# Moving one table ahead of another on VectorE, and re-ordering what waits for them, in an eight-core decoder block

## The chip, the cores and the metric

The kernel runs as one program on the eight cores of one Trainium2 chip. Each core computes 64 of the 512 tokens of the output and reads what it needs of the inputs itself; the cores do not talk to each other. The metric is device time in microseconds, from the start to the end of the slowest core.

## The reference

One layer of a hybrid decoder block, float32, on x of 512 tokens by 1024 channels:

```
h = rmsnorm(x, g_mix);  q, k, v, u, gate_a, gate_s = split(h @ w_in)
attn = diff_attention(q, k, v, rel_bias, lam)   # 8 heads; softmax of two maps, p0 - lam * p1, causal, T5 bias
y    = s5_ssm(u, ...)                           # 32 groups of 64 complex states: s = lam * s + B u;  y = C s + D u
z    = gelu(y) @ w_glu;  ssm = z_val * sigmoid(z_gate)
x    = x + (sigmoid(gate_a) * attn + sigmoid(gate_s) * ssm) @ w_out
x    = x + square(relu(rmsnorm(x, g_mlp) @ w1)) @ w2
out  = rmsnorm(x, g_final)
```

The state space branch is computed from tables of powers of its eigenvalues: one table, `lam_t`, has all powers up to 128 of each eigenvalue, real and imaginary; the other, `E1`, called the frame, has powers up to 64 of its phase alone.

## The kernel before, in words

**Weights in units.** All weight matrices are cut into units of 128 by 1024 floats, 512 KB each, which SyncE loads in one fixed order. The first 36 go through a ring `raw` of eight buffers. All later ones ("late" units) go to places in SBUF that earlier work has left: the table `late` lists the places, `LATE_ORDER` their order, and `load_unit` (L359) has, for each place, what SyncE waits for before it may write there. The places in `E1` wait for `states_done`, those in `lam_t` for the readout (`y_mm`), those in the ring for the use of the unit that lay there. SyncE issues in program order, so a wait holds back everything behind it.

**Bias rows.** Each head needs its relative-position bias, four transfers of 64 KB from a scratch in HBM (`load_bias`, L408), which SyncE issues at fixed points between the units. GpSimd then adds the causal mask (`mask_bias`, L489), and VectorE adds the result to the scores. The loads of the last head stand in the loop over late units, at index `L_RAW[2]` (L450 to L453).

**Heads.** TensorE goes through eight heads (L1467). In each it multiplies the keys (`keys`, L1309), transposes and combines the previous head's weights (`turn_w`, L1334), takes two units of gates (`own_unit`, L1278), and makes the scores (`scores`, L1322). Between these stand the steps of the state space branch:

- `turn_bb` (L1343, L1347) transposes B and u, which ScalarE copies (`copy_bbT`, `copy_uT`);
- `turn_lam(ri)` (L1359) transposes the real or imaginary half of `lam_t` through four PSUM banks, which ScalarE copies to `lam_T` (`copy_lam`, L642); the two halves use the same banks;
- `drive` (L1371) multiplies `lam_T` by u of all windows, and `own_drive` (L1384) the core's own 64 tokens, through the same banks, after VectorE has read the drive (`read_drive`, L1017);
- `readout` (L1396) in head 6 multiplies the states by the spread C, `cbd`.

The last head's `turn_w(7)` stands behind the first two GLU units (L1496).

**VectorE** works down one list: preparation, the spread of C into `cbd` (L884, `c_spread`), both tables grown together by doubling in `grow_tables` (L935), then for each head `pre(h)` (score plus bias, row maximum, L899) and `post(h)` (the `combine` matrix, L912), with the steps of the state space branch after them. `pre(h)` waits for the scores and for the masked bias. ScalarE takes the exponentials between `pre` and `post` (`exps`, L587). GpSimd does the masking adds and, after those of heads 6 and 7, splits of x (`split_xh`, L502).

Of the kernel before, what the change touches and what calls it, by code (L numbers as in the profile page):

```python
# [26 lines left out]
P = 128  # L27
SEQ, D_MODEL = 512, 1024
OWN = SEQ // CORES
# [10 lines left out]
UT = SSM_WIDTH // P  # L40
# [61 lines left out]
def build(nc, x, units, ssm_rates, ssm_bc, cols_of, sub_gain, lambdas, rel_bias, onehot, key_mask, g_final, out):  # L102
# [71 lines left out]
    late = []  # L174

    def late_places(name, places, offset):
# [9 lines left out]
    xh_p = [xh[:, 2 * (j % 2):2 * (j % 2) + 2, 512 * (j // 2):512 * (j // 2) + 512] for j in range(4)]  # L186
    late = (free_p + bbd_p + tmp_p + xhi_p + bbT_p + bb_p + decay_p + raw_p[0:2] + e1_p + raw_p[2:3] + lam_p + cbd_p + raw_p[3:]
            + qd_p + pk_p + bias_p + xh_p + whi_p + zt_p)
    LATE = len(late)
    L_BBD, L_TMP, L_XHI, L_BBT, L_BB, L_DECAY, L_E1, L_LAM, L_CBD = 9, 10, 11, 13, 14, 15, 18, 21, 25  # L190
    L_RAW = (16, 17, 20, 26, 27, 28, 29, 30)
    L_QD, L_BIAS, L_XH, L_WHI, L_ZT = 31, 33, 34, 38, 40
# [5 lines left out]
    junk = sb("junk", [P, 1024], offset=at["wT"])  # L198
    pw = sb("pw", [P, 8, 2, 2, PAIRS], offset=at["Pm"])
    b_nat = sb("b_nat", [P, 2, PAIRS, SSM_GROUP], offset=at["u_sb"] + 2048)  # L200
    bt = sb("bt", [P, 4, PAIRS, SSM_GROUP], offset=at["u_sb"] + 4096)
    c_nat = sb("c_nat", [P, 2, PAIRS, SSM_GROUP], offset=at["u_own"])
    junk2 = sb("junk2", [P, 1024], offset=at["wT"] + 4096)
# [46 lines left out]
    u_copied = sem("u_copied"); u_zeroed = sem("u_zeroed"); tables_seeded = sem("tables_seeded"); spread_zeroed = sem("spread_zeroed")  # L250
    bb_done = sem("bb_done"); bb_spread = sem("bb_spread"); c_spread = sem("c_spread"); lam_built = sem("lam_built")
    decay_set = sem("decay_set")
# [80 lines left out]
    def _(sp):  # L333
# [84 lines left out]
        for u in range(U_LATE):  # L418
            load_unit(u)
            if u == 1:  # L420
                load_rows()
            if u == 3:
                load_bc()
            if u == 5:
                load_lambdas()
            if u == 11:
                load_masks()
            if u == K_UNIT[3] + 1:
                load_x_own()
            if u == K_UNIT[0] + 2:  # L430
                load_bias(0)
            if u == K_UNIT[1] + 2:
                load_bias(1)
            if u - K_UNIT[3] in range(0, 3 * 5, 3):
                load_bias((u - K_UNIT[3]) // 3 + 2)
            if u in range(U_SLOT, U_SLOT + L_BBD):
                load_unit(U_LATE + u - U_SLOT)
            if u == K_UNIT[3]:
                load_unit(U_LATE + L_BBD)
                load_unit(U_LATE + L_TMP)  # L440
            if u == K_UNIT[4] + 1:
                for n in range(L_XHI, L_BBT):
                    load_unit(U_LATE + n)
            if u == K_UNIT[5] + 1:
                load_unit(U_LATE + L_BBT)
            if u == K_UNIT[6]:
                load_unit(U_LATE + L_BB)
            if u == K_UNIT[7]:
                load_unit(U_LATE + L_DECAY)
# [62 lines left out]
    def _(act):  # L512
# [59 lines left out]
        def drain_gate(n):  # L572

            g = G_GA + n
            act.wait_ge(unit_used, GROUPS[g][-1] + 1)
            half = slice(256 * (n % 2), 256 * (n % 2) + 256)
            nc.scalar.activation((ga, gs)[n // 2][:, half], ps[:, g % 2, 0:256], ACT.Tanh, scale=0.5).then_inc(drained_act, 1)

# [39 lines left out]
        def copy_u():  # L618

            act.wait_ge(bb_done, 2)  # L620
            act.wait_ge(c_spread, 4)
            nc.scalar.activation(u_own[:, :], ps[0:OWN, B_SSM, :], COPY).then_inc(u_copied, 1)
            nc.scalar.activation(u_sb[OWN:P, 0, :], ps[OWN:P, B_SSM, :], COPY).then_inc(u_copied, 1)
            for w in range(1, WINDOWS):
                nc.scalar.activation(u_sb[:, w, :], ps[:, B_SSM + w, :], COPY).then_inc(u_copied, 1)
# [23 lines left out]
        for u in range(U_LATE):  # L649
# [21 lines left out]
            if u in K_UNIT:  # L671
                h = K_UNIT.index(u)
                copy_k(h)
                if h == 0:
                    copy_bbT()
                    copy_uT()
                if h == 1:
                    copy_lam(1)
                if 0 < h <= FIRST:
# [5 lines left out]
                elif h in (2, 4, 6):  # L685
                    drain_gate(h // 2 - 1)
            if u == K_UNIT[0] + 2:
                copy_lam(0)
            if u in (K_UNIT[3] + 1, K_UNIT[4] + 1):
                for t in range(2):  # L690
                    split_xh(2 * ((u - K_UNIT[3]) // 3) + t)
# [70 lines left out]
    def _(dve):  # L762
# [117 lines left out]
        dve.wait_ge(spread_zeroed, 2)  # L880
        for ri in range(2):
            for g2 in range(2):
                rows, c = slice(64 * g2, 64 * g2 + 64), slice(16 * g2, 16 * g2 + 16)
                TS(cbd[rows, ri, :, c], c_nat[rows, ri, :, :], (1.0, -1.0)[ri], None, ALU.mult).then_inc(c_spread, 1)  # L884
        dve.wait_ge(bb_done, 2)
# [49 lines left out]
        def grow_tables(l):  # L935
# [9 lines left out]
            link(TT(w[3], t_im[:, :, known], p_re, ALU.mult))  # L945
            if 2 * n <= OWN:
                e = [t[:, 512:512 + PAIRS * n].rearrange("p (b q t) -> p b q t", q=4, t=n) for t in temps]
                a_re, a_im = (pw[:, l, ri, 1, :].rearrange(by_block, b=UT).unsqueeze(3).to_broadcast([P, UT, 4, n])
                              for ri in range(2))
                e_re, e_im = (E1[:, ri, :, :].rearrange("p (q b) t -> p b q t", b=UT) for ri in range(2))  # L950
                link(TT(e[0], e_re[:, :, :, 0:n], a_re, ALU.mult))
                link(TT(e[1], e_im[:, :, :, 0:n], a_im, ALU.mult))
                link(TT(e[2], e_re[:, :, :, 0:n], a_im, ALU.mult))
                link(TT(e[3], e_im[:, :, :, 0:n], a_re, ALU.mult))
            square_powers(l) if 2 * n < WIN else settle()
            link(TT(t_re[:, :, new], w[0], w[1], ALU.subtract))
            link(TT(t_im[:, :, new], w[2], w[3], ALU.add))
            if 2 * n <= OWN:
                link(TT(e_re[:, :, :, n:2 * n], e[0], e[1], ALU.subtract))
                link(TT(e_im[:, :, :, n:2 * n], e[2], e[3], ALU.add))  # L960
            settle()
# [41 lines left out]
        pre(0)  # L1003
        post(0)

        t4 = [rt[:, k, :] for k in range(4)]
# [210 lines left out]
    def _(pe):  # L1217
# [249 lines left out]
        for h in range(N_HEADS):  # L1467
# [3 lines left out]
            if h == 0:  # L1471
                turn_group(G_Q + 1)
                turn_bb()
            elif h == 1:
                turn_lam(1)
            elif h == 6:
                readout()
            own_unit(K_UNIT[h] + 1, h_own_rows, None)
            if h == N_HEADS - 1:
                scores(h)  # L1480
            own_unit(K_UNIT[h] + 2, h_own_rows, None)
            if h == 0:
                turn_lam(0)
            elif h == 1:
                drive()
            elif h == 2:
                own_drive()
            if h < N_HEADS - 1:
                scores(h)


# [123 lines left out]
```

## Time and profile before

| | us |
|---|---|
| median of 3 runs | 267.06 (266.58 to 268.11) |
| the profiled execution's own time | 268.79 |
| its span on the slowest core, 6 | 267.0 |
| spans of all cores | 263.9 to 267.0 |
| TensorE busy, core 6 | 258.9 |
| VectorE, ScalarE, GpSimd busy | 120.0, 62.0, 31.2 |

The span is from the first to the last instruction of a core in one profiled execution. In rows of a timeline the columns are start, duration (both us), engine, line, operation, what is written from what is read, and in brackets how long the engine stood idle just before and what released it. In rows of the chain they are start, duration and what ran. Rows of stretches give the length, each engine's busy time with its count, the granted TensorE clock (1.00 is full), the share of time that the DMA engines were busy, and GB/s. Rows of DMA issues end with the time from issue to landing in us. PE is TensorE, DVE VectorE, ACT ScalarE, POOL GpSimd, SP SyncE. A VectorE instruction's duration can overlap the next one's by a tenth of a microsecond.

### The profile page before, as it was taken

The numbers are of one execution on the slowest core, as the hardware profiler recorded it, in microseconds if no ns is written. First come the engines' busy times: TensorE is split into PE (matmuls) and PEld (weight loads), VectorE is DVE, ScalarE is ACT, GpSimd is POOL, SyncE is SP. The second block draws the span as 40 slices with busy tenths as digits, with TensorE's granted clock in tenths as the row PEclk, the third lists the DMA queues.
The fourth block names the chain that finished last, engine by engine and source line by source line (L and its number), as shares of the span: only waits on it lengthen the run. The fifth ranks groups of instructions, "written<-read, shape, count | busy, mean of one in ns | idle before, by whom it ended". The sixth has DMA issues, their size and how long they took to land.

```text
span 267.0 us, 4213 instructions; the slowest of 8 cores (263.9 to 267.0 us)
## 1 busy us (share of the span) xinstructions
PE 258.9 (97%) x1636; PEld 148.8 (56%) x1636; DVE 120.0 (45%) x310; ACT 62.0 (23%) x131; POOL 31.2 (12%) x39
## 2 busy tenths in 40 slices
PE   7999999999999999999999999999899999999992
PEld 7954344447485655455465567788636556533330
DVE  0667999994104989889553231111212211210002
ACT  2473021226141113131182233211311011000002
POOL 7000000030101011317151001410000000000000
PEclk9999999999999999999999889999999999999999
DMA  5799999489999998878769979962999999999961
GB/s 144 228 261 276 240 307 344 119 277 303 325 322 297 271 339 251 240 205 248 251 212 327 339 250 304 330 232 56 300 311 330 347 336 348 347 299 321 317 199 39
DMA packets 22603, 72.02 MB, mean 270 GB/s; under 512 B 3096, under 2 KB 3352, under 8 KB 22584
## 3 DMA queue, kind: packets, MB, share of 16 engines
q1 hardware_dynamic: 21952, 70.94, 84.2%
q10 hardware_dynamic: 632, 0.82, 1.3%
q8 instruction: 13, 0.21, 0.3%
q14 instruction: 6, 0.05, 0.1%
HBM read 70.83 MB, written 0.92 MB: 269 GB/s over the span
## 4 chain that ended last, share of the span: by engine, by line
PE 91%; DMA 5%; ACT 1%; DVE 0%; issue 0%; SPq 0%
PE ps L1278 23%; PE ps L1309 21%; PE ps L1449 13%; PE ps L1253 8%; DMA xh<-x 3%; PE ps L1322 3%; PE ps L1221 3%; PE ps L1223 3%; PE ps L1222 3%; PE ps L1334 3%; PE ps L1256 3%; PE ps L1432 2%; DMA raw<-units 2%; PE ps L1287 1%; PE ps L1371 1%; PE ps L1359 1%
## 5 line engine op out<-in xcount | busy, mean ns | idle before, releaser
L1309 PE MATMUL ps<-hT,raw 128*128 128x512 f32 x128 | 56.5, 594 | 0.0
L1309 PEld LDWEIGHTS ps<-hT,raw 128*128 128x128 f32 x128 | 24.2, 190 | 30.5 <-issue 30.5
L489 POOL TENSOR_TENSOR bias<-bias,mask 128x512 f32<-128x512 f32 x8 | 13.5, 1690 | 114.3 <-DMA bias<-frow_dram 114.3
L1278 PE MATMUL ps<-raw,hT 128*64 128x256 f32 x192 | 24.0, 391 | 0.0
L1253 PE MATMUL ps<-raw,hT 128*128 128x512 f32 x48 | 21.7, 601 | 0.0
L1278 PEld LDWEIGHTS ps<-raw,hT 128*64 128x64 f32 x192 | 12.7, 138 | 8.7 <-issue 3.0
L1253 PEld LDWEIGHTS ps<-raw,hT 128*128 128x128 f32 x48 | 8.8, 190 | 12.8 <-issue 12.0
L502 POOL TENSOR_TENSOR xh_lo<-xh,xh_hi 128x512 fp32r<-128x512 f32 x8 | 12.6, 1582 | 28.4 <-ACT xh_hi L610 28.4
L1228 PE MATMUL ps<-ident 128*128 128x128 f32 x82 | 12.8, 321 | 1.8 <-POOL ident L476 1.8
L899 DVE CUSTOM_DVE_ANT_0 Pm<-ps,bias 128x512 f32<-128x512 f32 x8 | 5.5, 690 | 19.2 <-PE ps L1322 19.2
L1198 DVE SCALAR_TENSOR_TENSOR fr<-ps,x_rs 128x256 f32<-128x256 f32 x8 | 3.4, 425 | 23.8 <-PE ps L1287 23.8
L583 ACT ACTIVATE kT<-ps 128x512 f32<-128x512 f32 x8 | 4.8, 598 | 39.4 <-PE ps L1309 39.4
L1228 PEld LDWEIGHTS ps<-ident 128*128 128x128 f32 x82 | 11.8, 170 | 2.6 <-POOL ident L476 1.8
L1221 PE MATMUL ps<-wT_hi,xh_hi 128*128 128x512 f32 x32 | 13.0, 406 | 0.0
L1223 PE MATMUL ps<-wT_hi,xh_lo 128*128 128x512 f32 x32 | 12.5, 390 | 0.0
L1222 PE MATMUL ps<-wT_lo,xh_hi 128*128 128x512 f32 x32 | 12.5, 389 | 0.0
L1209 DVE TENSOR_TENSOR result<-ps,gfin 128x512 f32<-128x512 f32 x1 | 0.7, 693 | 25.7 <-ACT x_sq L752 25.7
L1161 DVE TENSOR_SCALAR ZT<-ps,cols 128x512 f32<-128x512 f32 x4 | 3.0, 750 | 20.1 <-PE ps L1223 20.1
L587 ACT ACTIVATE Pm<-Pm,mx 128x512 f32<-128x512 f32 x8 | 5.8, 724 | 26.0 <-DVE mx L903 26.0
L1334 PEld LDWEIGHTS ps<-combine,Pm 128*128 128x128 f32 x64 | 8.7, 199 | 3.9 <-issue 3.9
L554 ACT ACTIVATE tmp<-ps 128x256 f32<-128x256 f32 x10 | 3.8, 386 | 29.9 <-PE ps L1278 25.8
L1322 PE MATMUL ps<-kT,q_diag 128*128 128x512 f32 x16 | 9.1, 652 | 0.0
(304 smaller groups left out, 402.2 us busy)
## 6 DMA issues: line engine op xcount, KB each, us to landing
raw<-units SPq DMA_DIRECT2D x36, 512.0 KB, 9.2
late_free<-units SPq DMA_DIRECT2D x26, 512.0 KB, 12.8
late_raw<-units SPq DMA_DIRECT2D x16, 512.0 KB, 11.8
late_lam<-units SPq DMA_DIRECT2D x8, 512.0 KB, 11.5
xh<-units SPq DMA_DIRECT2D x6, 512.0 KB, 6.6
xh<-x SPq DMA_DIRECT2D x4, 512.0 KB, 8.4
bias<-frow_dram SPq DMA_DIRECT2D x32, 64.0 KB, 4.1
late_xhi<-units SPq DMA_DIRECT2D x4, 512.0 KB, 11.4
```

Source lines behind the costliest of these rows:

```text
L489: nc.gpsimd.tensor_tensor(bias[:, h % 2, :], bias[:, h % 2, :], mask[:, :], ALU.add).then_inc(bias_masked, 1)
L502: TT(xh_lo[:, :, c], xh[:, :, c], xh_hi[:, k % 4, :, :].bitcast(F32), ALU.subtract).then_inc(xh_lo_done, 1)
L1221: MM(dst, a_hi, b_hi, start=start, stop=False)
L1222: MM(dst, a_hi, b_lo, start=False, stop=False)
L1223: return MM(dst, a_lo, b_hi, start=False, stop=stop)
L1228: nc.tensor.transpose(ps[:, 1, P * t:P * t + P], ident[:, :], ident[:, :])
L1253: mm = MM(ps[:, B_SSM + t, :], hT[:, k, WIN * t - OWN:WIN * t + OWN], w_in, start=(k == 0), stop=(k == KT - 1))
L1278: mm = MM(ps[OWN * e:OWN * e + OWN, group_bank(g), 0:256].rearrange("p (n v) -> p n v", v=P), rows[:, k, :], columns[:, :, e, :], start=(i ...
L1309: mm = MM(ps[:, B_K, :], raw_of(u)[:, k // 4, c], hT[:, k, :], start=(k == 0), stop=(k == KT - 1))
L1322: MM(ps[:, B_ATT, :], q_diag[:, h, :], kT[:, :], start=True, stop=True).then_inc(score_ready, 1)
L1334: mm = MM(turned_w(h)[:, t, :], Pm[:, P * t:P * t + P], combine[:, :], start=True, stop=True)
L1449: mm = MM(ps[OWN * e:OWN * e + OWN, B_MLP, :], rows[:, k, :], raw_of(u)[:, e, :], start=False, stop=stop, tile_position=(0, OWN * e), skip ...
```

## The change

- `grow_tables` grows `lam_t` alone. The frame `E1` is grown by a new function `grow_frame`, six levels of six instructions in the scratch `rt`, which lies over `lam_t`; VectorE runs it behind `post(0)`, when both halves of `lam_t` have been transposed (`lam_turned`).
- The four instructions that spread C into `cbd` stand behind the frame. ScalarE's `copy_u` does not wait for them any more; the first gate drain, which overwrites C's new place in `ga`, does.
- The powers `pw` lie over `x_own`, not over `Pm`; the load of `x_own` waits for the frame (`frame_built`) and is issued three units later.
- TensorE's order: `turn_lam(0)` stands between the two gate units of head 0, `turn_lam(1)` behind that head's scores; `drive` and `own_drive` stand behind `turn_w` of heads 1 and 2, ahead of the gate units. ScalarE copies both halves behind head 0's first gate unit.
- SyncE issues the loads into the places in `lam_T`, `bbT`, `Bb` and `decay` one unit sooner, and the two places in `E1` stand ahead of the first two ring places in `late`. With that `L_RAW[2]` is 25, where it was 20.

```
-    late = (free_p + bbd_p + tmp_p + xhi_p + bbT_p + bb_p + decay_p + raw_p[0:2] + e1_p + raw_p[2:3] + lam_p + cbd_p + raw_p[3:]
+    late = (free_p + bbd_p + tmp_p + xhi_p + bbT_p + bb_p + decay_p + e1_p + raw_p[0:2] + lam_p + cbd_p + raw_p[2:]
             + qd_p + pk_p + bias_p + xh_p + whi_p + zt_p)
-    L_BBD, L_TMP, L_XHI, L_BBT, L_BB, L_DECAY, L_E1, L_LAM, L_CBD = 9, 10, 11, 13, 14, 15, 18, 21, 25
-    L_RAW = (16, 17, 20, 26, 27, 28, 29, 30)
+    L_BBD, L_TMP, L_XHI, L_BBT, L_BB, L_DECAY, L_E1, L_LAM, L_CBD = 9, 10, 11, 13, 14, 15, 16, 20, 24
+    L_RAW = (18, 19, 25, 26, 27, 28, 29, 30)
...
-    pw = sb("pw", [P, 8, 2, 2, PAIRS], offset=at["Pm"])
+    pw = sb("pw", [P, 8, 2, 2, PAIRS], offset=at["x_own"])
...
-    c_nat = sb("c_nat", [P, 2, PAIRS, SSM_GROUP], offset=at["u_own"])
+    c_nat = sb("c_nat", [P, 2, PAIRS, SSM_GROUP], offset=at["ga"])
...
-            if u == K_UNIT[3] + 1:
+            if u == K_UNIT[4] + 1:
+                sp.wait_ge(frame_built, 1)
                 load_x_own()
...
-            if u == K_UNIT[4] + 1:
+            if u == K_UNIT[4]:
                 for n in range(L_XHI, L_BBT):
                     load_unit(U_LATE + n)
-            if u == K_UNIT[5] + 1:
+            if u == K_UNIT[5]:
                 load_unit(U_LATE + L_BBT)
-            if u == K_UNIT[6]:
+            if u == K_UNIT[5] + 2:
                 load_unit(U_LATE + L_BB)
-            if u == K_UNIT[7]:
+            if u == K_UNIT[6] + 2:
                 load_unit(U_LATE + L_DECAY)
         for n in range(L_DECAY + 1, L_RAW[2]):
             load_unit(U_LATE + n)
...
+            if n == 0:
+                act.wait_ge(c_spread, 4)
             nc.scalar.activation((ga, gs)[n // 2][:, half], ps[:, g % 2, 0:256], ACT.Tanh, scale=0.5).then_inc(drained_act, 1)
...
-                if h == 1:
-                    copy_lam(1)
...
-            if u == K_UNIT[0] + 2:
+            if u == K_UNIT[0] + 1:
                 copy_lam(0)
+                copy_lam(1)
...
+        def grow_frame(l):
+
+            n = 1 << l
+            e = [rt[:, j, 0:PAIRS * n].rearrange("p (b q t) -> p b q t", q=4, t=n) for j in range(4)]
+            a_re, a_im = (pw[:, l, ri, 1, :].rearrange(by_block, b=UT).unsqueeze(3).to_broadcast([P, UT, 4, n]) for ri in range(2))
+            e_re, e_im = (E1[:, ri, :, :].rearrange("p (q b) t -> p b q t", b=UT) for ri in range(2))
+            link(TT(e[0], e_re[:, :, :, 0:n], a_re, ALU.mult))
+            link(TT(e[1], e_im[:, :, :, 0:n], a_im, ALU.mult))
+            link(TT(e[2], e_re[:, :, :, 0:n], a_im, ALU.mult))
+            link(TT(e[3], e_im[:, :, :, 0:n], a_re, ALU.mult))
+            settle()
+            link(TT(e_re[:, :, :, n:2 * n], e[0], e[1], ALU.subtract))
+            link(TT(e_im[:, :, :, n:2 * n], e[2], e[3], ALU.add))
             settle()
...
         pre(0)
         post(0)
+        dve.wait_ge(lam_turned, 2 * UT)
+        for l in range(OWN.bit_length() - 1):
+            grow_frame(l)
+        nc.vector.sem_inc(frame_built, 1)
+        for ri in range(2):
+            for g2 in range(2):
+                rows, c = slice(64 * g2, 64 * g2 + 64), slice(16 * g2, 16 * g2 + 16)
+                TS(cbd[rows, ri, :, c], c_nat[rows, ri, :, :], (1.0, -1.0)[ri], None, ALU.mult).then_inc(c_spread, 1)
...
             elif h == 1:
-                turn_lam(1)
+                drive()
+            elif h == 2:
+                own_drive()
             elif h == 6:
                 readout()
             own_unit(K_UNIT[h] + 1, h_own_rows, None)
+            if h == 0:
+                turn_lam(0)
             if h == N_HEADS - 1:
                 scores(h)
             own_unit(K_UNIT[h] + 2, h_own_rows, None)
-            if h == 0:
-                turn_lam(0)
-            elif h == 1:
-                drive()
-            elif h == 2:
-                own_drive()
             if h < N_HEADS - 1:
                 scores(h)
+            if h == 0:
+                turn_lam(1)
```

## Rows read from the trace of the kernel before

**Rows 1.** List of cores: span and mean granted clock.

```profile
core 1: 265.6 us, clock 0.992
...
core 4: 264.0 us, clock 0.999
...
core 6: 267.0 us, clock 0.989
```

**Rows 2.** Waits of TensorE, core 6: total, times, longest; the first of four.

```profile
PE ps L1228 <- POOL ident L476: 1.8, 1, 1.8
```

**Rows 3.** Chain of work, core 6, heads 0, 2 and 7.

```profile
62.08 1.88 PE ps L1278 x16
63.96 1.90 PE ps L1359 x16
65.86 0.86 PE ps L1322 x2
...
89.71 0.84 PE ps L1334 x8
...
152.91 1.22 PE ps L1334 x8
```

**Rows 4.** Chain of work, core 1, head 7 and the turn behind it.

```profile
146.78 1.01 PE ps L1278 x8
147.79 1.05 PE ps L1322 x2
...
151.59 1.03 PE ps L1334 x8
```

**Rows 5.** Timeline of ScalarE, core 6, head 0.

```profile
62.27 0.39 ACT L634 ACTIVATE uT<-ps 128x256 f32<-128x256 f32 x1
...
64.58 2.07 ACT L642 ACTIVATE lam_T<-ps 128x512 f32<-128x512 f32 x4 [1.28 <-PE ps L1359]
```

**Rows 6.** Stretch 31.0 to 52.4, core 6: VectorE's instructions on the frame alone.

```profile
31.00:52.40 21.40, 9.80 (x36) 1.00 0.86 274
```

**Rows 7.** Stretch 27.6 to 29.0, core 6: VectorE's instructions on cbd alone.

```profile
27.60:29.00 1.40, 1.15 (x4) 1.00 0.39 88
```

**Rows 8.** Timeline of VectorE, core 6, head 1.

```profile
82.88 0.69 DVE L899 CUSTOM_DVE_ANT_0 Pm<-ps,bias 128x512 f32<-128x512 f32 x1 [13.89 <-PE ps L1322]
...
84.85 0.25 DVE L912 TENSOR_SCALAR combine<-lam_ident,sums 128x64 f32<-128x64 f32 x1
85.02 4.61 DVE L1017 TENSOR_TENSOR rt<-ps,win_w 128x1024 f32<-128x1024 f32 x4
```

**Rows 9.** Timeline of GpSimd, core 4, a masking add.

```profile
84.34 1.27 POOL L489 TENSOR_TENSOR bias<-bias,mask 128x512 f32<-128x512 f32 x1 [12.27 <-DMA bias<-frow_dram]
```

**Rows 10.** Timeline of VectorE, core 4, at the same time.

```profile
84.40 1.26 DVE L912 TENSOR_SCALAR combine<-lam_ident,sums 128x64 f32<-128x64 f32 x1
```

**Rows 11.** Timeline of SyncE, core 6: issues of head 7's bias and later.

```profile
130.04 1.84 SPq L416 DMA_DIRECT2D bias<-frow_dram  x4
...
136.23 2.66 SPq L406 DMA_DIRECT2D late_lam<-units  x4
138.93 1.19 SPq L406 DMA_DIRECT2D late_cbd<-units  x1
```

**Rows 12.** DMA issues from 138.0 to 139.9 on cores 6, 0 and 1.

```profile
late_cbd<-units SPq DMA_DIRECT2D x1, 512.0 KB, 10.4
...
late_cbd<-units SPq DMA_DIRECT2D x1, 512.0 KB, 7.3
...
late_cbd<-units SPq DMA_DIRECT2D x1, 512.0 KB, 11.7
```

**Rows 13.** Timeline of SyncE, core 1: the load into cbd.

```profile
138.41 1.59 SPq L406 DMA_DIRECT2D late_cbd<-units  x1
```

**Rows 14.** Stretch 140.0 to 142.5, core 6: engines, clock, DMA share, GB/s.

```profile
140.00:142.50 2.50, 2.50 (x7) 1.11 (x6) 1.55 (x6) 1.20 (x3) 0.99 (x1) 1.00 0.97 339
```

**Rows 15.** Timeline of GpSimd, core 6: the splits behind the last masking add.

```profile
138.04 2.95 POOL L502 TENSOR_TENSOR xh_lo<-xh,xh_hi 128x512 fp32r<-128x512 f32 x2
```

More of the change, by code:

```diff
@@ L250, in build @@
     u_copied = sem("u_copied"); u_zeroed = sem("u_zeroed"); tables_seeded = sem("tables_seeded"); spread_zeroed = sem("spread_zeroed")
-    bb_done = sem("bb_done"); bb_spread = sem("bb_spread"); c_spread = sem("c_spread"); lam_built = sem("lam_built")
+    bb_done = sem("bb_done"); bb_spread = sem("bb_spread"); c_spread = sem("c_spread"); lam_built = sem("lam_built"); frame_built = sem("frame_built")
     decay_set = sem("decay_set")
@@ L620, in copy_u @@
             act.wait_ge(bb_done, 2)
-            act.wait_ge(c_spread, 4)
             nc.scalar.activation(u_own[:, :], ps[0:OWN, B_SSM, :], COPY).then_inc(u_copied, 1)
@@ L880, in _ @@
         dve.wait_ge(spread_zeroed, 2)
[L881 to L884, printed above, removed]
         dve.wait_ge(bb_done, 2)
@@ L945, in grow_tables @@
             link(TT(w[3], t_im[:, :, known], p_re, ALU.mult))
[L946 to L954, printed above, removed]
             square_powers(l) if 2 * n < WIN else settle()
@@ L957, in grow_tables @@
             link(TT(t_im[:, :, new], w[2], w[3], ALU.add))
-            if 2 * n <= OWN:
-                link(TT(e_re[:, :, :, n:2 * n], e[0], e[1], ALU.subtract))
-                link(TT(e_im[:, :, :, n:2 * n], e[2], e[3], ALU.add))
+            settle()
[8 more added lines that the diff above has]
+            link(TT(e[3], e_im[:, :, :, 0:n], a_re, ALU.mult))
+            settle()
+            link(TT(e_re[:, :, :, n:2 * n], e[0], e[1], ALU.subtract))
+            link(TT(e_im[:, :, :, n:2 * n], e[2], e[3], ALU.add))
             settle()
```

## The prediction

> **What bounds the kernel now.** I read the list of cores first: cores 4 and 6 run the same program in 264.0 and 267.0 us, at mean granted clocks of 0.999 and 0.989 [rows 1]. So up to 3.0 us of the slowest core's time depends on which core loses clock, and not on order. TensorE's list of waits comes next: it has four entries, of which the longest is 1.8 us at the very start [rows 2]. Last, the chain of work in heads 0 to 2 and 7: its pieces are TensorE's own, and each begins where the one before it ends [rows 3, 4]. Here the reader is to see that nothing in the stage that the edit rearranges releases TensorE late. Putting VectorE's work elsewhere can therefore give TensorE nothing back; it can only cost, by a worse order on TensorE or by a new wait.
>
> **TensorE's own order.** Each projection of a head's weight units comes in two units that take 1.88 us together [rows 3]. Alone, one unit takes 1.01 [rows 4], so two separated units take 2.02: the real half of the lambda table, put between them, costs 0.14. The scores of head 0 follow transposes now and take 0.86 [rows 3]; behind a unit of half-array products, as in head 7, scores take 1.05 [rows 4]: 0.19 more. The transposes of the real half keep 1.90 [rows 3], since they stand behind a unit before and after. The two drives change places with the projections and keep their neighbours' kinds, so I take them at nothing; from 0 to 0.2 us either way, a changeover's price, is open. Sum +0.33 (0 to 0.5).
>
> **What the early turn waits for.** The real half of the table now has one unit of cover instead of two. On core 6 it would start at 62.08 + 1.01 = 63.09. It waits for uT's copy, which ends at 62.27 + 0.39 = 62.66 [rows 5], and for the table itself, which VectorE ends some 11 us earlier than before: the frame's 36 instructions (9.80 us) [rows 6] and the four spreads of C (1.15 us) [rows 7] now stand behind it. Cost nothing; without uT's copy in time, at most its 0.39 us. The imaginary half stands behind scores(0) and waits for the four copies of the first, 2.07 us [rows 5], done by about 65.9, before scores(0) ends at 67.05. ScalarE's second four copies end near 69.8, and head 0's exponentials now queue behind them; combine is ready near 71.3 (69.8, plus the 2.14 us from reading scores to combine in head 1, 82.88 to 85.02, less the 0.69 of the reading itself [rows 8]), while keys of head 1 hold TensorE past 75. Nothing.
>
> **The frame behind the first softmax.** It starts near 71.3 and takes 9.80, so the frame ends at 81.1 and C's spreads at 82.3. VectorE was idle for 13.89 us here [rows 8], which is what hides it: the scores of head 1 come at 82.88 + 0.33 = 83.2, so 0.9 us is left. If that is used up, head 1's softmax and the read of the drive come late. The read ends at 85.02 + 4.61 = 89.63, and the own drive, now directly behind turn_w(1), starts at 89.71 + 0.84 = 90.55 [rows 3, 8]; another 0.9 us. So 1.8 us of delay are free, and each further one costs TensorE one. What could delay it is GpSimd's masking add: on core 4 such an add ran from 84.34 for 1.27 us [rows 9], and VectorE's combine beside it took 1.26 [rows 10] where core 6's took 0.25 [rows 8]. One or two adds can fall into the frame: 1.0 to 2.0 us, all but 0.2 of it free. The Trainium skill ("SBUF — State Buffer", "SBUF: two separate sides") speaks against such a move: VectorE instructions with two SBUF inputs and GpSimd lock the same port pair, and the later one stands for the whole of the other's instruction. By that, an estimate, two adds would block for up to 2.5 us and the sum would grow by 0.7; core 4's row agrees in kind. I take nothing, the one add being the likelier; the range's end is 0.2.
>
> **SyncE's queue: places opened sooner.** The loads into lam_T, bbT, Bb and decay stand one unit earlier. An opened place is worth something only if TensorE waits for weights, and it does not [rows 2]; the waits that now come sooner in the queue hold back the units behind them by a few microseconds at most, which the same absence of waits hides. Nothing either way; if a unit came late it would show as TensorE idle before a key or a gate unit. x_own waits for the frame, but stands behind the bias loads of head 3, which wait for head 1's score read (82.88 + 0.69 + 0.33 = 83.9 [rows 8]), after the frame's 81. Nothing.
>
> **SyncE's queue: the last head's bias rows.** This is the step that costs. The four bias loads of head 7 are issued at index L_RAW[2], and that index moves from 20 to 25. They stood behind the two loads into the frame's places and went out at 130.04 to 131.88. Now they stand behind those, two ring places, four lam places and the cbd place. The lam loads wait for the readout and start at 136.23; the cbd issue ends at 138.93 + 1.19 = 140.12 [rows 11]. With +0.33, the bias rows go out from 140.5 to 142.3, ten microseconds later, behind 2.6 MB.
>
> The cbd load landed 10.4 us after issue on core 6, 7.3 on core 0 and 11.7 on core 1 [rows 12]. That is 149.3 on core 6 and, with core 1's issue at 138.41 [rows 13], 150.1 there. Another 0.26 MB at 339 GB/s [rows 14] is 0.8 us. One unit of 0.52 MB no longer stands ahead (raw's third place, now behind), which takes off 0 to 1.5; I take half. With the shift of 0.33 the rows land at 149.7 on core 6 and 150.4 on core 1. Then come the masking add, 1.27 [rows 9], and from reading scores to combine 2.14 [rows 8]: 153.1 and 153.8. TensorE reaches turn_w(7) at 152.91 + 0.33 = 153.24 on core 6 and 151.59 + 0.33 = 151.92 on core 1 [rows 3, 4]. So core 6 has no wait and core 1 waits 1.9. GpSimd follows the mask at once with two splits, 2.95 us [rows 15], which used to end before; they overlap the combine, and one blocked combine costs up to 1.0 [rows 10]: I take 0.6. So core 6 waits 0.5 and core 1 waits 2.5. On a core whose load lands in 7.3 the wait is nothing. Bounds: 0, and 0.75 + 1.9 + 1.0 = 3.7 on core 1 if no unit is taken off. Behind turn_w(7) stand the rest of the GLU units, and on ScalarE the split of head 7, so the whole wait passes to the end.
>
> **The sum.** Core 6: 267.0 + 0.33 + 0.5 = 267.8. Core 1: 265.6 + 0.33 + 2.5 = 268.4, now the slowest, and on another execution any core may carry both the lost clock and the wait, for which I add 0.2: span +1.6. The profiled execution took 268.79 us, 1.73 above the median of 267.06; it would take 270.4, and the median 267.06 + 1.6 = 268.7.
>
> **The rivals.**
> *The rows land in time.* Every core behaves as core 0 (7.3 us) or the rows pass the units. For it: a quarter of a megabyte is little, and landing times differ by 4.4 us between cores. Against it: the stretch moves 339 GB/s and has no room. The time is 267.06 + 0.33 = 267.4. Beside it, the Trainium skill ("DMA: Bandwidth & Descriptors", "Queues, rings and completion order") says that a queue's transfers need not complete in the order of issue, since each engine has its own ring; by that the rows could be complete ahead of the slowest part of cbd. No row of before shows it.
> *The frame comes late.* Past 1.8 us the own drive waits: two blocked adds and 0.8 us more would give 267.06 + 0.33 + 1.0 = 268.4 if the bias rows are hidden. For it: 36 instructions in a gap of 13.89. Against: the count above.
> *Faster.* Core 6 is 3.0 us behind core 4 for lost clock, core 1 is 1.6 behind [rows 1]. If the new order keeps the clock whole on cores 6 and 7 (turn_w(7) alone is 1.22 against core 1's 1.03 [rows 3, 4]), core 1 leads: 267.06 - 1.4 + 0.33 = 266.0; if on all cores, 267.06 - 2.6 + 0.33 = 264.8. It decides when the slowest core gains more than 1.7 and no wait above 0.5 arises. Against it: the order of head 7, where it happens, stays as it was.
>
> **How the numbers follow.** A run of this kernel tells about 0.5% (1.3 us) from no change: under 265.7 is faster, over 268.4 slower. Chances: bias rows late 0.55 (its own range 267.7 to 270.8, 0.45 of it above 268.4), rows in time 0.31, frame late 0.09 (half above), faster 0.05. So slower 0.50, same 0.45, faster 0.05. The predicted time is 268.7. The range from 266.6 to 270.6 leaves out most of the fast case and the top of the late one (3.7 + 0.33 on a core that has also lost clock).
>
> **What the next profile would show.** Right: bias loads of head 7 issued past 140; GpSimd's eighth masking add at 148 or later instead of before the splits at 138.04 [rows 15]; VectorE's last score read released by GpSimd, not TensorE; an idle TensorE before turn_w(7); scores(0) at 1.05. The frame on VectorE from 71 to 81, and the own drive not released by VectorE. Wrong: the eighth add ending before scores(7), or TensorE idle in front of the own drive, or the loss in another stage.

## The result and the profile after

The changed kernel takes 272.4 us (median of 4 runs, 271.85 to 273.32) where the kernel before took 267.29 beside it: a ratio of 1.0194 (95% interval 1.0150 to 1.0237), about 5.1 us slower. The sign was the forecast's likeliest, the size was not: 268.7 was predicted, and 272.4 lies above the range's end of 270.6. (Two kernels below, those with ten unread transposes and with the turn moved alone, fell mostly into a disturbed state with one die's clock lowered; their times are those of the two runs and the one run that did not.)

The profiled execution took 272.75 us. Its list of cores (span, mean granted clock) already shows that this is no common shift: the spans of before lay between 263.9 and 267.0, and now three cores are at 264.8 to 266.1 and five at 267.8 to 271.0.

```profile
core 3: 264.8 us, clock 0.999
...
core 7: 271.0 us, clock 0.992
```

TensorE's list of waits on core 7 (total, times, longest) has a new first entry, which answers to [rows 2]: 3.1 us, once. L1342 is the line of `turn_w` now, and the wait is that of head 7.

```profile
PE ps L1342 <- DVE combine L909: 3.1, 1, 3.1
```

The chain of work of core 7 through heads 0 to 2 (start, duration, what) answers to [rows 3]. L1317 is now the keys, L1330 the scores.

```profile
54.73 7.06 PE ps L1317 x16
...
67.20 1.06 PE ps L1330 x2
...
84.38 6.87 PE ps L1317 x16
```

The same rows on core 6 before:

```profile
53.54 7.06 PE ps L1309 x16
...
82.84 6.87 PE ps L1309 x16
```

From the keys of head 0 to those of head 2 it is 84.38 - 54.73 = 29.65 us; before it was 82.84 - 53.54 = 29.30. There is no wait in these heads.

VectorE's timeline on core 7, heads 0 and 1, answers to [rows 6, 8]: the frame runs from 71.89 to 83.22, C's spreads follow, and head 1's score read comes 0.26 us after the scores end at 84.38.

```profile
71.89 0.17 DVE L954 TENSOR_TENSOR rt<-E,pw 128x16 f32<-128x16 f32 x1
...
76.05 0.42 DVE L954 TENSOR_TENSOR rt<-E,pw 128x256 f32<-128x256 f32 x1
76.39 1.49 DVE L955 TENSOR_TENSOR rt<-E,pw 128x256 f32<-128x256 f32 x1
...
82.53 0.69 DVE L960 TENSOR_TENSOR E<-rt 128x512 f32<-128x512 f32 x1
83.36 1.25 DVE L1012 TENSOR_SCALAR cbd<-c_nat 64x256 f32<-64x256 f32 x4
84.64 0.69 DVE L896 CUSTOM_DVE_ANT_0 Pm<-ps,bias 128x512 f32<-128x512 f32 x1
```

SyncE's timeline on core 7, where [rows 11] had the bias issues at 130.04: they now come last.

```profile
137.77 2.92 SPq L406 DMA_DIRECT2D late_lam<-units  x4
140.73 0.96 SPq L406 DMA_DIRECT2D late_cbd<-units  x1
141.73 1.84 SPq L416 DMA_DIRECT2D bias<-frow_dram  x4
```

The chain of core 7 in head 7 goes from those issues to TensorE. This is the new wait, step by step.

```profile
143.13 9.19 DMA bias<-frow_dram
...
152.39 1.28 POOL bias L490
...
153.78 0.69 DVE Pm L896
...
154.70 0.82 ACT Pm L590 x2
...
155.75 0.41 DVE combine L909
...
156.20 1.10 PE ps L1342 x8
157.31 7.02 PE ps L1286 x48
```

The last line is the part that no step had foreseen. Six GLU units (48 products) take 7.02 us here; on core 0 before they took 5.33:

```profile
151.94 5.33 PE ps L1278 x48
```

The table of stretches says why (length, busy time and count of PE, PEld, DVE, ACT and POOL, granted clock, DMA share, GB/s). On core 7, which stood idle for 3.1 us, the granted clock falls to 0.50, the lower of TensorE's two levels (1.2 against 2.4 GHz):

```profile
154.00:156.00 2.00, 0.00 (x0) 0.00 (x0) 1.05 (x5) 1.08 (x3) 2.00 (x2) 1.00 0.95 301
156.00:158.00 2.00, 1.80 (x12) 1.44 (x14) 0.39 (x2) 0.66 (x2) 0.10 (x1) 0.84 1.05 309
158.00:160.00 2.00, 2.00 (x12) 1.20 (x10) 0.95 (x3) 0.00 (x1) 0.00 (x0) 0.50 0.87 281
```

Core 6, which stood idle for 1.1 us, keeps 1.00:

```profile
154.00:156.00 2.00, 2.00 (x19) 1.35 (x20) 1.18 (x3) 0.66 (x2) 0.00 (x0) 1.00 1.02 281
```

By core, the wait at `turn_w(7)` and the time of the 48 products behind it, as the timeline groups them (5.40 us where the clock stays at 1.00):

| core | 0 | 1 | 2 | 3 | 4 | 5 | 6 | 7 |
|---|---|---|---|---|---|---|---|---|
| wait, us | 1.1 | 2.7 | 3.1 | 0.7 | 1.9 | 3.3 | 1.1 | 3.1 |
| 48 products, us | 5.40 | 7.09 | 7.09 | 5.40 | 7.09 | 6.97 | 5.40 | 7.09 |

The theory, then: the late bias rows make TensorE idle at `turn_w(7)`, the idle time is followed by a clock at half for some microseconds, and both pass to the end. Rivals: the clock falls for something else in this stretch; or the loss has other parts, in the frame, in the order or in the opened places. The first has ground to stand on: in the profiled execution of before, cores 6 and 7 had a granted clock of 0.81 from about 145 to 160 us, with TensorE busy throughout and no wait.

```profile
156.00:158.00 2.00, 2.00 (x18) 1.27 (x16) 0.42 (x1) 0.00 (x0) 0.00 (x0) 0.81 0.58 154
```

That level is not held on any core of the changed kernel between 144 and 168 us, where the clock is at 1.00 or at 0.50 but for the microsecond of a change.

### The profile page after: what moved, and what is told of

Read it like the earlier page. It is cut to its first block, busy times and chain, and to the rows that moved or that the text cites. A ratio compares the mean times of both kernels' runs of the same rounds, so it can differ in the third digit from the quotient of the medians.

```text
span 271.0 us, 4216 instructions; the slowest of 8 cores (264.8 to 271.0 us)
## 1 busy us (share of the span) xinstructions
PE 258.3 (95%) x1636; PEld 148.1 (55%) x1636; DVE 118.5 (44%) x310; ACT 61.8 (23%) x131; POOL 27.5 (10%) x39
## 4 chain that ended last, share of the span: by engine, by line
PE 84%; DMA 7%; SPq 2%; DVE 2%; ACT 2%; issue 1%; POOL 0%; DVEq 0%; ACTq 0%
PE ps L1286 20%; PE ps L1317 18%; PE ps L1457 12%; PE ps L1261 8%; DMA xh<-x 4%; DMA bias<-frow_dram 3%; PE ps L1229 3%; PE ps L1231 3%; PE ps L1230 3%; PE ps L1264 3%; PE ps L1330 2%; PE ps L1342 2%; PE ps L1440 2%; PE ps L1379 1%; PE ps L1295 1%; SPq L406 1%
## 5 line engine op out<-in xcount | busy, mean ns | idle before, releaser
L1317 PE MATMUL ps<-hT,raw 128*128 128x512 f32 x128 | 56.3, 593 | 0.0
L1317 PEld LDWEIGHTS ps<-hT,raw 128*128 128x128 f32 x128 | 24.2, 190 | 30.0 <-issue 30.0
L490 POOL TENSOR_TENSOR bias<-bias,mask 128x512 f32<-128x512 f32 x8 | 11.3, 1407 | 133.1 <-DMA bias<-frow_dram 133.1
L503 POOL TENSOR_TENSOR xh_lo<-xh,xh_hi 128x512 fp32r<-128x512 f32 x8 | 11.1, 1403 | 17.1 <-ACT xh_hi L613 17.1
L1342 PEld LDWEIGHTS ps<-combine,Pm 128*128 128x128 f32 x64 | 8.3, 191 | 6.9 <-DVE combine L909 3.5
L1342 PE MATMUL ps<-combine,Pm 128*128 128x64 f32 x64 | 8.1, 270 | 3.1 <-DVE combine L909 3.1
```

The source lines that it names most:

```text
L490: nc.gpsimd.tensor_tensor(bias[:, h % 2, :], bias[:, h % 2, :], mask[:, :], ALU.add).then_inc(bias_masked, 1)
L503: TT(xh_lo[:, :, c], xh[:, :, c], xh_hi[:, k % 4, :, :].bitcast(F32), ALU.subtract).then_inc(xh_lo_done, 1)
L1317: mm = MM(ps[:, B_K, :], raw_of(u)[:, k // 4, c], hT[:, k, :], start=(k == 0), stop=(k == KT - 1))
L1342: mm = MM(turned_w(h)[:, t, :], Pm[:, P * t:P * t + P], combine[:, :], start=True, stop=True)
```

## The experiments

### The bias rows alone put back

```
-        for n in range(L_DECAY + 1, L_RAW[2]):
+        for n in range(L_DECAY + 1, L_LAM):
             load_unit(U_LATE + n)
         load_bias(N_HEADS - 1)
-        for n in range(L_RAW[2], N_UNITS - U_LATE):
+        for n in range(L_LAM, N_UNITS - U_LATE):
```

> The changed kernel with one edit: the bias loads of the last head are issued where they stood before, behind the two frame places and the first two ring places, ahead of the lam places. Theory (the late bias rows cost the time, first by TensorE's wait at the last turn_w, then by the clock that falls after it): no wait there, the granted clock whole from 153 to 164 us, and 267.3 + 0.33 = 267.6 us, at most 268.4. Rival 1 (the frame on VectorE or the new order in heads 0 to 2 costs it): the time stays above 270.5 with the last turn_w on time. Rival 2 (the frame places ahead of the ring places starve the weights): above 270.5, with TensorE released by a weight transfer somewhere.

Measured: 267.22 us against 266.83 for the kernel before on the same chip, ratio 1.0020 (1.0010 to 1.0029). Everything else of the change stays in, and the 0.39 us is what that costs. GpSimd's timeline on core 7 shows the last head's masking add back where it is early, ahead of the splits:

```profile
135.52 1.28 POOL L490 TENSOR_TENSOR bias<-bias,mask 128x512 f32<-128x512 f32 x1 [5.70 <-DMA bias<-frow_dram]
136.75 2.51 POOL L503 TENSOR_TENSOR xh_lo<-xh,xh_hi 128x512 fp32r<-128x512 f32 x2
```

No core waits at `turn_w(7)`, and all eight do the 48 products in 5.40. The spans are 264.0 to 265.3. So the frame on VectorE, the opened places and the early turn are hidden in these heads, and the late rows carry 1.74 of the 1.94 per cent, about 4.65 us.

One small wait remains that neither the prediction nor the kernel before has. TensorE's list of waits on core 7 of the changed kernel has two entries in one line where before there was one; the line belongs to `turn_mixed`, which transposes the gated mixture, far behind the heads.

```profile
PE ps L1449 <- DVE ga L1184: 1.0, 2, 0.8
```

Before, it reads 0.8 us, once. The second wait is of 0.2 us, stands on all eight cores of every kernel that holds the whole change, and is absent where the rows or the order alone were moved. On core 0 VectorE stands still ahead of it for 0.27 us, between two instructions of its list that followed each other directly before. No run shows why.

### The bias rows alone made late, in the kernel before

```
-        for n in range(L_DECAY + 1, L_RAW[2]):
+        for n in range(L_DECAY + 1, L_CBD + 1):
             load_unit(U_LATE + n)
         load_bias(N_HEADS - 1)
-        for n in range(L_RAW[2], N_UNITS - U_LATE):
+        for n in range(L_CBD + 1, N_UNITS - U_LATE):
```

> The kernel before with one edit: the bias loads of the last head are issued behind the load into cbd, which is where they stand in the changed kernel. Nothing else of the change is in it. Theory: the whole loss comes with this one move, 267.3 + 5.1 - 0.33 = 272.1 us (271 to 273), with waits of 0.5 to 3.5 us at the last turn_w and the granted clock falling behind the longer ones. Rival (order or frame): 267 to 268.

Measured: 272.63, ratio 1.0198 (1.0143 to 1.0253). This one step, without anything else of the change, makes the whole loss. (The rows stand behind one ring place more here than in the changed kernel.) The waits are 0.2 to 3.4 us. TensorE's list of waits on core 5 begins with

```profile
PE ps L1334 <- DVE combine L912: 3.0, 1, 3.0
```

and the table of stretches of core 5 has the clock at half behind it:

```profile
154.00:156.00 2.00, 1.56 (x8) 1.56 (x8) 0.38 (x1) 0.02 (x1) 0.33 (x1) 0.50 0.87 352
156.00:158.00 2.00, 2.00 (x10) 1.22 (x12) 1.03 (x3) 0.66 (x2) 0.00 (x0) 0.50 0.25 102
```

Core 7 waited nearly as long, 2.8 us, and kept its clock:

```profile
154.00:156.00 2.00, 1.53 (x14) 1.32 (x16) 0.40 (x1) 0.45 (x3) 0.37 (x1) 1.00 0.99 397
156.00:158.00 2.00, 2.00 (x22) 1.35 (x20) 1.61 (x4) 0.28 (x1) 0.00 (x0) 1.00 0.24 96
```

So a longer wait went with a fall more often, but its length alone did not decide it. Of the eight cores four fell (waits 1.8, 3.0, 3.1, 3.4) and four did not (0.2, 0.8, 1.1, 2.8).

### TensorE's new order alone, in the kernel before

The edit is the part of the diff shown above that concerns the heads on TensorE and ScalarE's `copy_lam`; nothing else is changed.

> The kernel before with TensorE's and ScalarE's new order of the lambda turns and the drives alone; VectorE and SyncE as before. Theory: from the keys of head 0 to the keys of head 2 the chain is 0.33 us longer (scores of head 0 at 1.05 instead of 0.86, two separate units at 1.01), no other change: 267.6 us. Rival 1 (the order matters more): above 269. Rival 2 (the order saves time by bringing the drive forward): below 266.

Measured: 267.3, ratio 1.0016 (1.0000 to 1.0032), 0.43 us. The interval reaches down to nothing, but the chain of core 4 shows the cost: from keys to keys it is 83.49 - 53.84 = 29.65, as in the changed kernel. So the order costs 0.35, most of the 0.39 of the first experiment.

### Ten transposes in the wait

```
+FILL = 10
...
             if u == U_GLU + 1:
+                for _ in range(FILL):
+                    nc.tensor.transpose(ps[:, B_K, 0:P], ident[:, :], ident[:, :])
                 turn_w(N_HEADS - 1)
```

> The changed kernel with ten transposes of the identity into an unused PSUM bank ahead of the last turn_w, so that TensorE works for about 1.4 us of the wait. The bias rows stay late. Theory (the fall of the granted clock at 156 to 160 us follows TensorE's idle time ahead of it and costs 1.7 us on the cores that wait longest): the turn comes no later than in the changed kernel, the clock stays whole or falls for less on the cores with waits of 2 to 3.3 us, and the time is 270.5 to 271.0 against 272.4. Rival (the clock falls for another reason, such as load on the chip): the clock falls as it did, and the time stays at 272.4 or rises by up to 1.4 on the cores that wait less.

Measured: 271.83 and 273.9, ratio 1.0228 (1.0175 to 1.0281), so no faster than the changed kernel; the expected time was missed. The fillers take 1.31 us, and the waits left are 0 to 1.9. On six cores the clock stays at 1.00. On two it falls: core 3 after 1.9 us, and core 7 after 1.6, whose timeline shows the products slow down, 20 of them in 3.50 us:

```profile
152.41 1.31 PE L1509 MATMUL ps<-ident 128*128 128x128 f32 x10
155.29 1.60 PE L1343 MATMUL ps<-combine,Pm 128*128 128x64 f32 x8 [1.58 <-DVE combine L910]
156.83 3.50 PE L1287 MATMUL ps<-late_free,yg 128*64 128x256 f32 x20
```

That fits the theory without deciding it; the kernel with 24 of them, below, covers the whole wait.

### The turn four units later

```
-            if u == U_GLU + 1:
+            if u == U_GLU + 5:
                 turn_w(N_HEADS - 1)
```

> The changed kernel, with the turn of the last head's weights four GLU units later on TensorE, behind the sixth unit instead of the second; the bias rows stay as late as the change makes them. Four units are 3.55 us of work that now lies in front of the turn, and the waits there were 0.7 to 3.3 us. Theory (rows late, TensorE idle, and the clock falling because it was idle): no wait above 0.3 us on any core, the clock whole from 150 to 164, the eight GLU units at 0.89 each, time 267.2 to 267.6, which is the kernel before plus the 0.35 of the new order. Rival (the clock falls for what the transfers or the other engines do in this stretch, not for the idle time): the rows still land at 150 to 153, GLU units still slow on four or five cores, time 268.5 to 269.5. Rival (the late mask moves something else behind it, such as GpSimd's splits for z): the wait moves to z's first products and the time stays above 270.

Measured: one undisturbed run of 271.82. The first part of the expectation failed: TensorE no longer waits at the turn, but now ahead of the third GLU unit, for 1.1 to 2.8 us. TensorE's timeline of core 1 names the landing of a weight unit for it:

```profile
150.37 1.90 PE L1286 MATMUL ps<-late_free,yg 128*64 128x256 f32 x16
155.11 1.39 PE L1286 MATMUL ps<-late_free,yg 128*64 128x256 f32 x9 [2.84 <-DMA late_raw<-units]
```

ScalarE's timeline of core 1 shows what it was instead:

```profile
153.93 0.72 ACT L590 ACTIVATE Pm<-Pm,mx 128x512 f32<-128x512 f32 x1 [6.05 <-DVE mx L900]
...
154.65 0.36 ACT L580 ACTIVATE gs<-ps 128x256 f32<-128x256 f32 x1
```

The gate drain ends at 155.01 and the unit starts at 155.11. On all eight cores 0.10 or 0.11 us lie between the two. The third unit writes the PSUM bank that this drain empties, and the drain stands in ScalarE's list behind the exponentials of head 7, which wait for the bias rows. By this the late rows hold TensorE in two places, of which the turn is the first; the last experiment tests it. Cores 1 and 4, idle for 2.8 and 2.1 us, took 5.36 us for the next 32 products; the others, idle for up to 2.0, took 3.67.

### Half of the delay

```
-        for n in range(L_DECAY + 1, L_RAW[2]):
+        for n in range(L_DECAY + 1, L_LAM + 2):
             load_unit(U_LATE + n)
         load_bias(N_HEADS - 1)
-        for n in range(L_RAW[2], N_UNITS - U_LATE):
+        for n in range(L_LAM + 2, N_UNITS - U_LATE):
```

> The changed kernel, with the last head's bias rows issued behind the first two loads into lam_T's places instead of behind all four and the load into cbd: some 2.5 us sooner, near 139, with 1.5 MB fewer ahead. If the landing is set by the bytes ahead in the queue, the rows take about 5 us to land instead of 8, land near 144 to 146, and no core waits: 267.2 to 267.6. If the landing takes 8 us wherever the issue stands in this stretch, they land near 147 to 150, three or four cores wait up to 0.8 us and the clock holds: 267.6 to 268.3.

Measured: 267.38, ratio 1.0018 (1.0007 to 1.0029), as with the rows put back. SyncE's timeline and GpSimd's on core 7 place the issues and the masking add:

```profile
136.82 0.80 SPq L406 DMA_DIRECT2D late_lam<-units  x2
137.67 3.30 SPq L416 DMA_DIRECT2D bias<-frow_dram  x4
```

```profile
145.52 1.27 POOL L490 TENSOR_TENSOR bias<-bias,mask 128x512 f32<-128x512 f32 x1 [15.46 <-DMA bias<-frow_dram]
```

The list of DMA issues gives a median landing of 5.1 us there, against 8.1 in the changed kernel on the same core: with three units fewer ahead the rows go out about 4 us sooner (137.67 against 141.73) and also land 3 us faster. So a landing of 8 us wherever the issue stands is out, and the bytes ahead are the likelier cause; as the issue came earlier too, this run doesn't separate the two. At half of the delay the rows come before the scores, and nothing of their cost is left.

### The two gate units together again

The bias rows stand where they were before, as in the first experiment, and

```
             own_unit(K_UNIT[h] + 1, h_own_rows, None)
-            if h == 0:
-                turn_lam(0)
             if h == N_HEADS - 1:
                 scores(h)
             own_unit(K_UNIT[h] + 2, h_own_rows, None)
+            if h == 0:
+                turn_lam(0)
             if h < N_HEADS - 1:
                 scores(h)
...
-            if u == K_UNIT[0] + 1:
+            if u == K_UNIT[0] + 2:
                 copy_lam(0)
                 copy_lam(1)
```

> The changed kernel with the last head's bias rows where they were before and the two gate units of head 0 together again, ahead of the real half of the lambda table; its imaginary half stays behind the scores of head 0, the drives behind the keys, the frame behind the first softmax. Theory (the 0.35 to 0.43 of the new order is the split pair of units, 0.14, and scores behind a unit, 0.19): both are undone, and the time is that of before, 266.8 (266.6 to 267.1). Rival (the loss lies in the drives ahead of the gate units, or the frame on VectorE in a busier place): it stays at 267.2.

Measured: 266.92 against 266.73, ratio 1.0009 (1.0000 to 1.0017). In the chain of core 5 the pair takes 1.88 again and the scores 0.86; from keys to keys it is 83.24 - 53.94 = 29.30, to the hundredth what it was before.

```profile
53.94 7.06 PE ps L1317 x16
...
62.49 1.88 PE ps L1286 x16
64.36 1.90 PE ps L1367 x16
66.26 0.86 PE ps L1330 x2
...
83.24 6.87 PE ps L1317 x16
```

So the 0.35 us of the order lay in the separated pair and in the scores behind a single unit. The 0.19 us that are left have about the size of the small wait at L1449, which stands in this kernel too, but they are too near the noise to be put down to it. This is the fastest version that holds the rest of the change, and it doesn't beat the kernel before; none here does. With nothing waiting in these heads, a re-ordering has nothing to win.

### Twenty-four transposes in the wait

The same edit as with ten, with `FILL = 24`.

> The changed kernel with 24 transposes of the identity that nobody reads, in place of ten, ahead of the turn of the last head's weights: about 3.7 us of TensorE work on every core, against waits of 0.7 to 3.3. Theory (the clock falls because TensorE stands idle): no wait above 0.3, the clock whole on every core from 150 to 164, the six GLU units behind the turn 5.3 us on every core, and the time is 266.8 + 0.35 + 3.7, less nothing, so 270.6 to 271.1. Rival (the clock falls for something else in the stretch): units of 6 to 7 us on some cores, and 272 to 273.

Measured: 270.27, ratio 1.0131 (1.0117 to 1.0145). This is below the 270.6 to 271.1 that was expected, as the transposes took 2.84 us and not 3.7. The kernel does these 2.84 us more on TensorE than the changed one, on every core, and is faster: by 2.1 us as the medians stand, by about 1.7 when each is set against the kernel before that ran beside it. The timeline of core 7 has 0.71 us of waiting left, the longest of all cores and more than the 0.3 that was expected, and the 48 products in 5.40, as on all eight:

```profile
152.09 2.84 PE L1509 MATMUL ps<-ident 128*128 128x128 f32 x24
155.64 1.10 PE L1343 MATMUL ps<-combine,Pm 128*128 128x64 f32 x8 [0.71 <-DVE combine L910]
156.67 5.40 PE L1287 MATMUL ps<-late_free,yg 128*64 128x256 f32 x48
```

The granted clock is 1.00 on all eight cores from 150 to 164. The rows are as late as ever, and so is the combine (155.6 against 156.2). The rival falls for the drops to 0.50: they go with the idle time, not with the transfers. The sum also comes close: 266.73 + 0.39 + 2.84 = 269.96, against 270.27, with up to 0.71 of waiting left.

### The turn later and the drain first

```
-        exps(N_HEADS - 1)
         drain_gate(3)
+        exps(N_HEADS - 1)
...
-            if u == U_GLU + 1:
+            if u == U_GLU + 5:
                 turn_w(N_HEADS - 1)
```

> The changed kernel, bias rows late as it makes them, with the turn of the last head's weights behind the sixth GLU unit, as in the run before this, and in addition ScalarE's last gate drain ahead of the last head's exponentials instead of behind them. In the run before this the third GLU unit started 0.10 us after the end of that drain on every core (idle 0.9 to 2.8 us): it writes the PSUM bank that the drain empties, and the drain stood behind the late softmax. Theory: with both moved nothing on TensorE is left that needs the late rows before 155.6 to 156.2, where the turn now stands; waits of 0 to 0.4, the clock whole on all cores from 150 to 164, time 267.2 to 267.7. Rival (clock and waits depend on the late transfers in some other way): waits above 1 us or slow GLU units remain and the time is 269 or more.

Measured: 267.28 against 266.73, ratio 1.0012 (0.9994 to 1.0030). The rows are late on every core, and it costs nothing any more. GpSimd's add of core 7 and TensorE beside it:

```profile
150.91 1.27 POOL L490 TENSOR_TENSOR bias<-bias,mask 128x512 f32<-128x512 f32 x1 [20.89 <-DMA bias<-frow_dram]
```

```profile
150.38 5.35 PE L1286 MATMUL ps<-late_free,yg 128*64 128x256 f32 x48
155.66 1.10 PE L1342 MATMUL ps<-combine,Pm 128*128 128x64 f32 x8
```

No core waits in this stage, and the clock stays at 1.00. So both waits behind the late rows are found, and no third shows.

## Why the prediction had the right step and the wrong size

**TensorE's own order: right.** +0.33 was worked out; the traces give 29.65 - 29.30 = +0.35, the run with the order alone +0.43, and putting the pair together takes it out of the chain again. The scores behind a single unit took 1.06, as the row of head 7 had said.

**The early turn, the frame and the opened places: right for these heads.** They cost nothing there that the first experiment could show; the wait of 0.2 us at L1449 was not foreseen. The margin was used up, though: the frame ended at 83.22 on core 7, one of its instructions having taken 1.49 us beside a masking add (its like took 0.42), and the score read began 0.26 us behind the scores, against 0.04 on core 6 before. The own drive didn't wait. The Trainium skill ("SBUF — State Buffer", "SBUF: two separate sides") says that the later of a VectorE instruction with two SBUF inputs and a GpSimd instruction that reads SBUF stands still for all of the other; the add ran from 76.09 for 1.50 us and the instruction ended 0.29 us behind it, 1.07 later than its like would have, which agrees.

**The bias rows: the right step.** They went out from 141.73 on core 7, the masking add behind their landing began at 147.9 to 152.39 on the eight cores, and TensorE waited at `turn_w(7)`. The rival "the rows land in time" is out; the three cores with waits of 0.7 to 1.1 came nearest to it. Nor did the rows pass the units: on every core the add began about 1 to 2 us behind the landing of the load into cbd.

**The sum: three terms wrong.**

1. *The base.* "Core 6: 267.0 + 0.33 + 0.5" and "Core 1: 265.6 + 0.33 + 2.5" set the wait against spans that had lost clock in that one execution. Core 6 had lost it in this very stage, at 0.81 for 15 us, which is some 2.8 of its 3.0 us behind core 4 (an estimate: 15 times 0.19). The 1.4 us by which core 6 had been behind core 1 were thus taken off the wait, and the rest, 1.6 with the 0.2 for chance, was added to the median. A median run has no such core: the kernels of 267.0 to 267.2 us here have spans of 263.6 to 265.3 on all cores. The 0.33 and the 2.5 should have gone onto the median whole: 269.9, or 1.2 more. And not one core was hit but several: all eight waited, and five lost clock.
2. *The wait.* 2.5 was forecast for core 1, and it waited 2.7; cores 2, 5 and 7 waited 3.1 to 3.3, and the slowest, core 7, 3.1. The nearness on core 1 is partly luck. The rows landed 8.7 us behind the end of their issue there (8.8 on core 7), where 8.2 had been worked out. Against that, the combine beside the splits lost 0.15 us (0.40 to 0.42 beside 0.25 [rows 8]), not 0.6. On the slowest core the wait was 0.6 longer than forecast.
3. *"So the whole wait passes to the end."* It did, and more: the clock at half behind it added 7.09 - 5.40 = 1.69 us. The rows of before held no wait in this stage, and the prediction counted the wait as lost time alone, with nothing for the clock and no reason given. The bound of 3.7 + 0.33 was for that reason no bound.

268.7 + 1.2 + 0.6 + 1.7 = 272.2, against 272.4 measured; this was added up afterwards, and no single run measures each term by itself. The failing step is thus the bias rows' term of the sum, forecast at 1.6 with the order's 0.33 in it, where rows and clock together measured 4.65 without it.

On the clock, the Trainium skill ("TensorE: Matmul & The Clock Gate", "Part 1: The HAM clock gate (the "warmup" mystery)") describes a gate that lets through all or half of the pulses, according to how busy TensorE has been; the granted 1.00 and 0.50 around the wait of core 7 agree, and in the kernel with 24 transposes, whose results nobody reads, the clock stayed at 1.00. The 0.81 of cores 6 and 7 before is neither of the two.

**What stays open.** Why one core kept its clock after 2.8 us of idle time and others lost it after 1.6 to 1.9; and why the same rows land so differently from core to core (waits from 0.7 to 3.3 us in one execution). Nor is it shown why cores 6 and 7 of before lost clock to 0.81 without a wait, or why VectorE stands still ahead of L1449 in kernels with the whole change. None of these was tried.

## What to carry to other kernels

A small load that moves behind large ones in an issue order is late by its issue, and here it was late once more by its longer landing; look for everything that stands behind its consumer, on every engine, as the first wait that is cured can uncover a second on the same cause. A wait on TensorE in the midst of dense work is to be priced with the clock behind it (1.7 us here) as well as by its length, and added to the median run, not to a core that has lost its clock in the one profiled execution. Where TensorE waits for nothing, a change elsewhere gives it nothing back and can only find a new wait.

## What was not expected of the hardware

- Behind a wait of TensorE in the midst of dense work the granted clock fell to 0.50 on five cores of the changed kernel, four of the second experiment and two each of the fourth and the fifth (waits of 1.6 to 3.4 us); the next 48 products then took 6.4 to 7.9 us in place of 5.40 (in the fifth experiment, 32 took 5.36 in place of 3.67). Five cores with waits of 1.6 to 2.8 us kept theirs.
- Adding 2.84 us of unneeded work in front of a wait made the kernel faster: 272.4 to 270.27 us, or about 1.7 us against the kernels before that ran beside each.
- In the same stretch two cores of the kernel before ran at a granted clock of 0.81 for 15 us with no wait at all; core 6 took 6.50 us for the 48 products.
- The trace named a landing weight unit as the releaser of the third GLU unit on most cores (2.84 us on core 1), while the unit followed the end of ScalarE's drain by 0.10 us throughout, and moving that drain took the wait away.
- GpSimd's instructions slowed VectorE's very unevenly: 1.07 us for a product of two SBUF tensors beside a masking add, 0.15 for the combine beside two splits, where it had lost 1.01 beside a masking add [rows 8, 10].
